# Ends of the two expert loops: one-hot matrices before the last gate-up product, and one combine moved with them

**Profile.** The page is one execution under the profiler, slowest core; times in us unless marked ns, Lnnn a source line. Parts: engine busy times, 40 slices in busy tenths (PEclk is TensorE's granted clock), DMA queues, the critical chain, the costliest instruction groups (busy, mean ns, idle before and its releaser), DMA issues. The chain is left out here.

```text
span 2342.0 us, 25349 instructions
## 1 busy us (share of the span) xinstructions
PE 2102.9 (90%) x9926; PEld 1228.7 (52%) x9926; DVE 854.9 (37%) x1622; ACT 399.9 (17%) x875; POOL 239.5 (10%) x465
## 2 busy tenths in 40 slices
PE   8999999999999998998877877789999988777776
PEld 4454448888886885573322222268764633222222
DVE  2355626666535539451111110165572411110114
ACT  2222411000003007321000000120061110000001
POOL 3121102000000001211111101000000111100110
PEclk9999999999999999999999899999999999999999
DMA  8568826322122205059999999943213899999997
GB/s 279 189 213 286 292 87 233 108 72 102 65 65 105 72 1 216 28 228 387 402 427 428 426 427 414 406 152 108 74 56 135 332 423 413 428 428 427 426 422 281
DMA packets 130741, 589.10 MB, mean 252 GB/s; under 512 B 18105, under 2 KB 29825, under 8 KB 105693
## 3 DMA queue, kind: packets, MB, share of 16 engines
q1 hardware_dynamic: 115008, 548.74, 58.8%
q0 software_dynamic: 15040, 38.85, 4.6%
q10 hardware_dynamic: 604, 0.27, 0.1%
HBM read 571.34 MB, written 30.65 MB: 257 GB/s over the span
## 5 line engine op out<-in xcount | busy, mean ns | idle before, releaser
L2525 PE MATMUL ps<-ring,arena 128*64 128x512 f32 x1920 | 439.2, 597 | 92.9 <-ACT arena L2574 51.9
L2525 PEld LDWEIGHTS ps<-ring,arena 128*64 128x64 f32 x1920 | 139.8, 137 | 361.8 <-issue 275.0
L2563 PE MATMUL ps<-ring,arena 128*64 128x512 f32 x928 | 235.5, 666 | 56.7 <-DMA ring<-in_expert_w_down 48.3
L2603 DVE TENSOR_TENSOR arena<-ps,arena 128x512 f32<-128x512 f32 x32 | 22.1, 691 | 501.3 <-PE ps L2525 501.3
L2563 PEld LDWEIGHTS ps<-ring,arena 128*64 128x64 f32 x928 | 80.1, 152 | 192.1 <-issue 185.2
L2608 DVE TENSOR_TENSOR arena<-ps,arena 128x1024 f32<-128x1024 f32 x30 | 36.7, 1225 | 324.7 <-PE ps L2563 324.7
L1187 PE MATMUL ps<-hT,ring 128*128 128x256 f32 x640 | 141.6, 379 | 0.0
L1187 PEld LDWEIGHTS ps<-hT,ring 128*128 128x128 f32 x640 | 121.7, 190 | 16.3
L2574 ACT ACTIVATE arena<-ps,mod 128x128 f32<-128x128 f32 x128 | 48.1, 456 | 347.6 <-PE ps L2515 347.6
L1187 PE MATMUL ps<-ring 128*128 128x256 f32 x480 | 106.9, 379 | 0.0
L1573 PE MATMUL ps<-ring 128*128 128x256 f32 x480 | 106.1, 379 | 0.0
(11 more groups left out here) (446 smaller groups left out, 2890.5 us busy)
## 6 DMA issues: line engine op xcount, KB each, us to landing
ring<-in_expert_w_gate SPq DMA_DIRECT2D x60, 2048.0 KB, 17.3
ring<-in_expert_w_up SPq DMA_DIRECT2D x58, 2048.0 KB, 18.1
ring<-in_expert_w_down SPq DMA_DIRECT2D x56, 2048.0 KB, 18.4
ring<-in_ada_w SPq DMA_DIRECT2D x24, 2048.0 KB, 11.0
ring<-in_diff_w_in SPq DMA_DIRECT2D x6, 2048.0 KB, 8.3
ring<-in_sb_w_in SPq DMA_DIRECT2D x6, 2048.0 KB, 19.1
ring<-in_ffn_w_gate SPq DMA_DIRECT2D x5, 2048.0 KB, 13.1
ring<-in_ffn_w_val SPq DMA_DIRECT2D x5, 2048.0 KB, 8.2
```

Source lines behind the costliest of these rows:

```text
L2525: mm = pe.matmul(k.ps[slots, 2 + kind, :], k.xT[:, c, slots], w[:, c, :], start=(c == 0), stop=(c == KD - 1))
L2563: mm = pe.matmul(k.ps[slots, 5 + half, :], k.hTt[:, c, slots], w[:, c, half * 512:(half + 1) * 512], start=(c == 0), stop=(c == KH - 1))
L2603: dve.tensor_tensor(k.hid[:, :], k.ps[:, 3, :], k.sg[:, :], ALU.mult).then_inc(m.hidden, 1)
```

**Old kernel.**

- median of 3 runs: 2344.9 us (2343.55 to 2349.17)
- profiled execution, its own time: 2343.82 us
- span of the profile: 2342.0 us
- PE busy (TensorE matmul): 2102.9 us, 90%
- DVE busy (VectorE): 854.9 us, 37%
- ACT busy (ScalarE): 399.9 us, 17%
- DMA, mean over the span: 252 GB/s
- DMA, in the slices of the expert loops: up to 428 GB/s

**Task.**

```python
N_EXPERTS, TOP_K, EXPERT_HIDDEN, MOE_BLOCK = 32, 2, 512, 128

def expert_dispatch(xf, expert_ids, weights, w_gate, w_up, w_down):
...
    def run_block(args):
        xb, e = args
        hid = jax.nn.silu(xb @ w_gate[e]) * (xb @ w_up[e])
        return hid @ w_down[e]

    ys = lax.map(run_block, (xs, block_expert)).reshape(n_slots, D)
    ys = ys * slot_w[:, None].astype(ys.dtype)
    out = jnp.zeros((N + 1, D), ys.dtype).at[slot_tok].add(ys)
    return out[:N]

def second_block(...):
    for i in range(2):
...
        h = rms_norm(x, norm2_g[i]) * (1.0 + sc2) + sh2
        x = x + g2 * hierarchical_moe(h, ...)
    return rms_norm(x, final_norm_g)
```

**Change tried.**

`moe_vector` is split so that, in the last pair of each layer, VectorE first moves the transposed tokens out (`turned`), then builds the one-hot matrices (`last_slots_vector`), and only then waits for the gate-up product and forms `hid` (`hidden`). In the last layer `combine_vector` for tile 0 is put between the one-hot matrices and `hidden(last)`; it was the first step of `final_vector`. `last_hot` gets an address that no longer lies over the tiles of the gate-up product, and its wait for `hid` is gone.

```diff
-def moe_vector(dve, k, m, a, t, ch):
-
-    def hidden(i):
+def moe_vector(dve, k, m, a, t, ch, cb=None):
+
+    def turned(i):
         dve.wait_ge(m.x_turned, i + 2)
         dve.wait_ge(m.upped, i + 1)
         for c in range(KD // 2, KD):
             ins = dve.tensor_scalar(k.xT[:, c, :], k.ps[:, 1, (c - 4) * P:(c - 3) * P], m.norm.gain(c), m.norm.shift(c),
                                     ALU.mult, ALU.add)
         ins.then_inc(m.xT_dve, 1)
+
+    def hidden(i):
         dve.wait_ge(m.upped, i + 2)
         dve.wait_ge(m.silu, i + 1)
         dve.wait_ge(m.h_turned, i + 1)
...
     with dve.Fori(0, last - 2) as i:
+        turned(i + 2)
         hidden(i + 2)
         results(i + 2)
+    turned(last)
+    last_slots_vector(dve, k, m, ch, last, t.whole)
+    if cb:
+        combine_vector(dve, k, t, cb, 0)
     hidden(last)
-    last_slots_vector(dve, k, m, ch, last, t.whole)
 
 
 def last_slots_vector(dve, k, m, ch, last, whole):
...
-    dve.wait_ge(m.hidden, last + 2)
     ch.after(done)
...
-    combine_vector(dve, k, t, cb, 0)
     combine_vector(dve, k, t, cb, 1, (0,))
     final_ys_vector(dve, k, cb, 0)
...
-    k.last_hot, k.last_diag = at(10240, TT, P), at(9216, 4, P)
+    k.last_hot, k.last_diag = at(12800, TT, P), at(9216, 4, P)
...
-            moe_vector(dve, k, m, a, k.tails[1], ch)
+            moe_vector(dve, k, m, a, k.tails[1], ch, last)
```

More of the change, by code:

```diff
@@ L2612, in moe_vector @@
     for i in range(2):
+        turned(i)
         hidden(i)
```

**Outcome.** New time over old: 1.0026, so close to no change.

The changed kernel takes 2350.45 us (median of 19 runs, 2347.96 to 2353.82) against 2344.12 us before (median of 19). The ratio is 1.0026, 95% interval 1.0019 to 1.0032: slower by about 6 us. It lies inside the predicted range and on the predicted side, but the sum was +3.2 us, half of what was lost.

What follows compares the result with a forecast made beforehand. The prediction took VectorE's gapless run in the last layer's tail to set the end. A first `ys` 3.3 us late, less 0.1 us at the first layer's barrier, gave +3.2 us (0.14%): 2348.0 us, range 2344.0 to 2352.0.

Steps and rivals of the forecast that it cites:

- `hid` 3.6 us late: Last layer's tail: stored results land 0.9 us after `hid` could start, VectorE combines for 2.6 us, `hid` forms 3.6 us late.
- The left half of the down product taken at 3.65 us: Last layer's tail: TensorE's down product starts 2.17 us behind `hid`, takes 3.65 us; the first `ys` comes 3.3 us late.
- Nothing behind the first `ys` changes: Last layer's tail: VectorE's 9.66 us to the second `ys` stay the same and gapless, so the delay reaches the end undiminished.
- The sum: Whole kernel: +3.3 us in the last layer's tail and -0.1 us at the first layer's barrier give +3.2 us, 0.14%.
- The one-hot move worth something alone: Last layer's tail: moving 2.26 us of one-hot work into VectorE's idle time before `hid` would, taken alone, shorten VectorE's run.
- The first layer, whose barrier was to come at most 0.1 us sooner: First layer's end: one-hot work leaves the barrier's path, but TensorE's path is as long; at most 0.1 us gained.

**Why the prediction had the side right and half the size.**

The main cause of the 6.3 us that were lost (2344.12 to 2350.45 us): VectorE runs in order, and a combine that needs data still in flight was put ahead of `hid`, which TensorE was waiting for. The stored results landed about 1.0 us behind the end of the last up product, the combine took 2.6 us, and `hid` started 3.70 us behind that product instead of at once. TensorE stood still for 4.44 us, against 0.79 before, and then ran its next product at the lower clock, which cost another 3.02 us. The forecast had the first half of this and not the second.

- **`hid` 3.6 us late: right.** The forecast added up the landing of the first tile of stored results, 0.9 us behind the up product, and 2.6 us of combining. From the start of the up product, `hid` began at 7.13 us before and at 10.79 us after, +3.66 us. With the combine alone moved, `hid` was 3.64 us behind the up product, and the stretch from the start of the last up product to the end of the kernel grew from 38.17 to 44.40 us, against 44.53 for the full change. With the tile's load issued ahead of the down weights and VectorE's order left as in the change, `hid` was 0.11 us behind the up product. So what matters is when landing and combine are done, and not the combine's place as such. (By an estimate from the same run, the earlier landing alone would have left `hid` some 1.1 us late: in that run the up product also ended 9.40 us behind the load's issue instead of 6.64, while load and combine took 7.7. And it still took 1.0013 times the time of before, 1.0003 to 1.0023: its new order of loads left the DMA engines nearly idle for some 4 us, and the last down weights came 1.9 us later.)
- **The left half of the down product taken at 3.65 us: the term that was mis-sized.** The forecast carried the duration over from the kernel before, although it had itself put a standstill of over 4 us in front of it. It measured 6.67 us, at a granted clock of 0.54 over the stretch against 1.00 before: +3.02 us. Filling the standstill with matmuls whose results nobody reads brought the product back to 3.65 us in both fillers tried (32 and 16 records), with `hid` 3.67 and 1.95 us late; with the combine alone moved, and a standstill of 4.38 us, it took 6.17 us. So the clock lengthened the product, and not `hid`'s lateness. The loads running beside it did not either: the DMA engines were no less busy beside a fast product (389 GB/s from 2317 to 2320 in the run with 16 records) than beside the slow one (282 GB/s on average). That the standstill brought the clock down rests on these four profiles, one of each kernel; in other runs the clock also fell behind shorter gaps (last section). The Trainium skill, "TensorE: Matmul & The Clock Gate", section "HAM oscillation — how this bites in real kernels", describes this pattern: a wait between bursts of matmuls throttles the array, and the next burst starts at half the clock. The trace agrees, 6.67 us against 3.65.
- **Nothing behind the first `ys` changes: right.** (`ys` is the step in which VectorE takes a half of the down product out of PSUM.) From the first `ys` to the end of the span it was 24.82 us before and 24.79 us after, so the delay reached the end whole.
- **The sum.** From the start of the up product to the first `ys`: +3.66 for `hid`, +3.02 for the clock, and -0.29 because VectorE used to reach that `ys` 0.40 us behind the product and now follows it by 0.11. That is +6.39 us, against +3.3 forecast. The forecast, too, let VectorE follow right behind the product, so nearly the whole difference is the clock. Its range, 2344 to 2352 us, was wide enough for either size; that the measured time lies in it does not bear out the sum.
- **The one-hot move worth something alone: not borne out, though not in the sum.** The forecast held that VectorE's gapless run sets the end, so that 2.26 us less work there would shorten it. With the one-hot matrices moved alone the time was 1.0003 times that of before (0.9992 to 1.0014). The first `ys` came 0.28 us sooner after `hid`, the second did not, since TensorE waits there for the right half of the down weights, which are issued only once the scatter of the pair before has landed. An engine without gaps isn't the only bound while another, waiting for a DMA, reaches the same point within 0.1 us (in the kernel before, TensorE's product ended at 2326.78 and VectorE took it up at 2326.84).
- **The first layer, whose barrier was to come at most 0.1 us sooner: right.** From `hid` to the first matmul behind the barrier it is 4.38 us instead of 4.46.
- **What the times leave open.** With the standstill filled by 16 records the time was 1.0012 times that of before (1.0002 to 1.0023); this interval overlaps that of the change (1.0019 to 1.0032), and the profile had two other falls of the clock in it. The clock's 3 us rest on the durations and granted clocks in the traces, not on the medians.

**What to carry to other kernels.**

Before work is moved into an engine's idle time, look up when its data lands, and not only how long the idle time is: on an in-order engine a wait is passed on to all that stands behind it. When a forecast makes TensorE stand still for microseconds, price the products behind it at the lower clock too, not at the durations of the trace before. And price work taken off a gapless engine only after looking at what the next engine on that path is waiting for.

**What the runs showed of the hardware.**

- TensorE's clock fell in less regular ways than expected. After standstills of 4.44 and 4.38 us the 16 matmul records of the down product's left half took 6.67 and 6.17 us instead of 3.65. But in one run, in which VectorE only waited for the tile ahead of `hid`, they took 5.35 us behind gaps of 0.95 and 0.68 us, while the same work behind gaps of 0.85 and 0.68 us took 3.65 us in another; and up products took 8.78 us instead of 7.09 behind gaps of 1.97 to 3.7 us in three runs, but 7.09 us behind gaps of 1.1 to 2.5 us in others. The 32 records behind the first layer's barrier took anything from 8.39 to 10.02 us in the eight profiles, always behind a gap of 2.88 to 2.97 us. So the gap alone doesn't tell when the clock falls.
- The load of the first tile of stored results (1 MB), issued behind 2 MB of weights, landed 7.6 us after its issue in both the kernel before and after; issued ahead of them, with the DMA engines busy for only 0.07 of their time, it landed after 5.0 us. The gain was lost again in part, because the DMA engines had stood nearly idle for some 4 us while the queue waited for the scatter, and the weights behind it came later.
